# Start of a streaming-encoder block: norm rows broadcast by TensorE, and another order of the first five products

### Which function is being tuned?

```python
h = layer_norm(concat([meta, x], 1), ln_emb_g, ln_emb_b)          # the embedding norm
lower = cumsum(softmax(lb_logits, axis=0), axis=0)                # bounds, (2, 512)
q, f, i, g, bq, bk, bv, ga, gb = split(h @ w_in, ...)             # 512 x 5, 128 x 2, 1024 x 2 columns
q = silu(q); f = lb + (1 - lb) * sigmoid(f); k = 1 - f; v = i
A = gated_linear_recurrence(q, k, v, log(f))                      # chunks of 64, state runs over all tokens
A = rms_norm(A) * a_norm_g * silu(g)
B = sliding_window_attention_with_sinks(rope(bq), rope(bk), bv)   # window 128 and the 16 meta tokens
m = sigmoid(ga + b) * (A @ W_pa) + sigmoid(gb + b) * (B @ W_pb)
h = layer_norm(ALPHA * h + m @ W_o, ln1_g, ln1_b)
out = layer_norm(ALPHA * h + relu(h @ W_up) ** 2 @ W_down, ln2_g, ln2_b)[:, 16:]
```

### What was edited?

The norm's two rows (4 KB each) are loaded once into one partition by ScalarE's DMA queue. TensorE multiplies a column of ones with each half row, which gives it on 128 partitions in PSUM, and ScalarE copies it to the tables. The embedding norm of tile 0 waits for these copies, half by half. The units go own f, ext f, own i, ext i, q. x_ext is sent ahead of all granules, x_prior's first tile behind 8 of them. The bounds' table is laid out on the host, so its load is contiguous. Six warm-ups are issued and not ten, into another bank. Granule 9's low part goes from POOL to VectorE, and the calls of the engines are put in the new order.

```diff
-WARM_UP, KEEP_WARM = 10, 12
+WARM_UP, KEEP_WARM = 6, 12
...
-    UNITS.extend([("own_f", shared["f"]), ("own_i", shared["i"]), ("q", block("w_in", C_Q)), ("ext_f", shared["f"]),
-                  ("ext_i", shared["i"]), ("f0", shared["f"])])
+    UNITS.extend([("own_f", shared["f"]), ("ext_f", shared["f"]), ("own_i", shared["i"]), ("ext_i", shared["i"]),
+                  ("q", block("w_in", C_Q)), ("f0", shared["f"])])
...
-LO_POOL = [g for g in range(NG) if (g >= GATES and g % 4 == 3) or (MIX <= g < FFN + 4 and g % 2) or g == 9]
+LO_POOL = [g for g in range(NG) if (g >= GATES and g % 4 == 3) or (MIX <= g < FFN + 4 and g % 2)]
...
         x_tile(0)
-        sp.dma_start(ident[:, :], c_ident).then_inc(ident_in, 16)
-        sp.dma_start(lng[:, :], ln_emb_g.partition_broadcast(P)).then_inc(lng_in, 16)
-        sp.dma_start(lnb[:, :], ln_emb_b.partition_broadcast(P)).then_inc(lnb_in, 16)
-        for g in range(6):
-            granule(g)
         x_tile(1)
-        for g in range(6, 12):
+        for g in range(8):
             granule(g)
         x_tile(2)
-        with nc.allow_non_contiguous_dma(reason="small per-channel tables"):
-            sp.dma_start(lbl[:, :, :], lb_logits.rearrange("a (h p) -> p a h", p=P)).then_inc(small_in, 16)
+        for g in range(8, 12):
+            granule(g)
+        sp.dma_start(lbl[:, :, :], t_bounds).then_inc(small_in, 16)
...
+        pe.wait_ge(pool_ones, 1)
+        pe.wait_ge(rows_in, 32)
+        for half in range(2):
+            for row in range(2):
+                mm(ps[:, 4 + 2 * half + row, :], ones[0:1, :], norm_rows[0:1, row, HALF * half:HALF * (half + 1)], True, True
+                   ).then_inc(pe_rows, 1)
         pe.wait_ge(ident_in, 16)
-        warm(WARM_UP)
+        warm(WARM_UP, 0)
         transpose_tokens(0)
         tokens("own_f", 0)
+        pe.wait_ge(act_rows, 4)
+        tokens("ext_f", 1, META, after={0: transpose_own_f})
         tokens("own_i", 0)
-        act_took(pe, "own_f")
-        transpose4(6, lambda h: fpre[:, P * h:P * (h + 1)], pe_fT)
-        tokens("q", 0, after={1: lambda: transpose_tokens(1)})
-        tokens("ext_f", 1, META)
         transpose_tokens(2)
-        act_took(pe, "q")
-        transpose4(7, lambda h: qpre[:, P * h:P * (h + 1)], pe_qT)
         tokens("ext_i", 1, META)
-        tokens("f0", 2)
+        tokens("q", 0)
+        tokens("f0", 2, after={0: transpose_q})
...
# ScalarE
+        act.dma_start(norm_rows[0:1, 0, :], ln_emb_g.rearrange("(o n) -> o n", o=1)).then_inc(rows_in, 16)
+        act.dma_start(norm_rows[0:1, 1, :], ln_emb_b.rearrange("(o n) -> o n", o=1)).then_inc(rows_in, 16)
+        act.dma_start(ident[:, :], c_ident).then_inc(ident_in, 16)
+        for half in range(2):
+            for row, to in enumerate((lng, lnb)):
+                act.wait_ge(pe_rows, 2 * half + row + 1)
+                copy(to[:, HALF * half:HALF * (half + 1)], ps[:, 4 + 2 * half + row, :]).then_inc(act_rows, 1)
...
# VectorE, tile 0 and the calls up to the own tile's forget gate
-        dve.wait_ge(lng_in, 16)
         for half in range(2):
             hs = slice(HALF * half, HALF * (half + 1))
+            dve.wait_ge(act_rows, 2 * half + 1)
             link(V.scalar_tensor_tensor(xb[:, 0, hs], xb[:, 0, hs], mv[:, 0, 0:1], lng[:, hs], ALU.subtract, ALU.mult))
-            if half == 0:
-                dve.wait_ge(pool_rstd, 1)
-                dve.wait_ge(lnb_in, 16)
+            dve.wait_ge(pool_rstd, 1)
+            dve.wait_ge(act_rows, 2 * half + 2)
             V.scalar_tensor_tensor(xb[:, 0, hs], xb[:, 0, hs], rstd[:, 0:1], lnb[:, hs], ALU.mult, ALU.add
                                    ).then_inc((dve_h0, dve_h)[half], 1)
-        w_low(1)
         hT_low(0)
-        w_low(6)
         stats_x(1)
-        w_low(9)
+        w_low(2)
         norm_x(1)
+        w_low(4)
+        hT_low(1)
+        w_low(8)
+        stats_x(2)
+        norm_x(2)
+        w_low(10)
+        hT_low(2)
         w_low(12)
-        stats_x(2)
-        hT_low(1)
-        norm_x(2)
...
-        w_low(13)
-        hT_low(2)
-        w_low(14)
...
         V.tensor_tensor(pin[:, 0, :], ps[:, 7, :], qsig[:, :], ALU.mult).then_inc(dve_q, 1)
+        w_low(14)
         stats_x(3)
-        w_low(16)
         decayed_keys(0)
         forget(1)
+        w_low(16)
```

More of the change, by code:

```diff
@@ L134 @@
 MIX, FFN = BLOCKS.index(("w_proj_b", 0, 2, 0, HALF)), BLOCKS.index(("w_up", 0, 2, 0, HALF))
-LO_POOL = [g for g in range(NG) if (g >= GATES and g % 4 == 3) or (MIX <= g < FFN + 4 and g % 2) or g == 9]
+LO_POOL = [g for g in range(NG) if (g >= GATES and g % 4 == 3) or (MIX <= g < FFN + 4 and g % 2)]
 def build(nc, x_own, x_ext, x_prior, ln_emb_g, ln_emb_b, weights, b_gate, lb_logits, a_norm_g, sink, ln1_g, ln1_b,
-          ln2_g, ln2_b, c_ident, c_tri, c_mask, c_rope, c_valid, out):
+          ln2_g, ln2_b, c_ident, c_tri, c_mask, c_rope, c_valid, t_bounds, out):
     b_gate, a_norm_g, sink = b_gate[0], a_norm_g[0], sink[0]
@@ L198, in build @@
     fst = sb("fst", [P, HEADS, P], at=at_X)
+    norm_rows = sb("norm_rows", [1, 2, D], at=at_X + 8 * HALF)
     off = [at_X]
@@ L252, in build @@
     lbl = sb("lbl", [P, 2, HEADS])
+    ones = sb("ones", [1, P])
     lbd = sb("lbd", [P, HEADS])
@@ L286, in build @@
     x_in = [sem(f"x_in{i}") for i in range(3)]
-    lng_in, lnb_in, ident_in, small_in, const_in, lbrow_in = (sem(n) for n in (
-        "ln_emb_g_in", "ln_emb_b_in", "ident_in", "small_in", "const_in", "lbrow_in"))
+    rows_in, ident_in, small_in, const_in, lbrow_in = (sem(n) for n in (
+        "ln_emb_rows_in", "ident_in", "small_in", "const_in", "lbrow_in"))
+    pool_ones, pe_rows, act_rows = (sem(n) for n in ("pool_ones", "pe_ln_emb_rows", "act_ln_emb_rows"))
     w_landed = [sem(f"w_landed{i}") for i in range(SLOTS)]
@@ L458, in mm, with warm @@
             return nc.tensor.matmul(o, lhsT, rhs, start=start, stop=stop, skip_group_check=True)
-        def warm(count):
+        def warm(count, bank=7):
             for _ in range(count):
-                mm(ps[:, 7, 0:P], ident[:, :], ident[:, :], True, True)
+                mm(ps[:, bank, 0:P], ident[:, :], ident[:, :], True, True)
         def product(name, o, still, k_of, first=True, last=True, after={}):
@@ L517, in tokens @@
                 pe.wait_ge(dve_lo0, 1)
-                after = {1: tile_ready}
+                after = {1: lambda: (tile_ready(), transpose_tokens(1))}
             else:
@@ L580, in _, with transpose_own_f, transpose_q @@
         last_banks = [ps[:, 0, 0:HALF // 2], ps[:, 1, 0:HALF // 2]]
+        def transpose_own_f():
+            act_took(pe, "own_f")
+            transpose4(6, lambda h: fpre[:, P * h:P * (h + 1)], pe_fT)
+        def transpose_q():
+            act_took(pe, "q")
+            transpose4(7, lambda h: qpre[:, P * h:P * (h + 1)], pe_qT)
+        pe.wait_ge(pool_ones, 1)
[4 more added lines that the diff above has]
+                   ).then_inc(pe_rows, 1)
         pe.wait_ge(ident_in, 16)
-        warm(WARM_UP)
+        warm(WARM_UP, 0)
         transpose_tokens(0)
         tokens("own_f", 0)
+        pe.wait_ge(act_rows, 4)
+        tokens("ext_f", 1, META, after={0: transpose_own_f})
         tokens("own_i", 0)
-        act_took(pe, "own_f")
-        transpose4(6, lambda h: fpre[:, P * h:P * (h + 1)], pe_fT)
-        tokens("q", 0, after={1: lambda: transpose_tokens(1)})
-        tokens("ext_f", 1, META)
         transpose_tokens(2)
-        act_took(pe, "q")
-        transpose4(7, lambda h: qpre[:, P * h:P * (h + 1)], pe_qT)
         tokens("ext_i", 1, META)
-        tokens("f0", 2)
+        tokens("q", 0)
+        tokens("f0", 2, after={0: transpose_q})
         decay_sums(0)
@@ L882, in decays @@
             fn(eD[0:rows, :], ps[0:rows, 4, :], ACT.Exp).then_inc(act_eD, 1)
-        w_high(1)
+        act.dma_start(norm_rows[0:1, 0, :], ln_emb_g.rearrange("(o n) -> o n", o=1)).then_inc(rows_in, 16)
[5 more added lines that the diff above has]
+                copy(to[:, HALF * half:HALF * (half + 1)], ps[:, 4 + 2 * half + row, :]).then_inc(act_rows, 1)
         hT_high(0)
+        w_high(4)
+        hT_high(1)
+        w_high(5)
+        taken("own_f", fpre[:, :])
         w_high(8)
-        taken("own_f", fpre[:, :])
+        forget(0)
         w_high(10)
         taken("own_i", pv[:, :])
+        hT_high(2)
         w_high(12)
-        hT_high(1)
-        taken("q", qpre[:, :])
-        w_high(14)
         act.wait_ge(dve_lbd, 1)
@@ L897, in _ @@
         fn(oml[:, :], lbd[:, :], ACT.Sigmoid, scale=-1.0)
-        fn(lbrow[:, :], sg[:, :], ACT.Sigmoid)
-        fn(omlrow[:, :], sg[:, :], ACT.Sigmoid, scale=-1.0).then_inc(act_lb, 1)
+        fn(lbrow[:, :], fl[:, :], ACT.Sigmoid)
+        fn(omlrow[:, :], fl[:, :], ACT.Sigmoid, scale=-1.0).then_inc(act_lb, 1)
         act.wait_ge(pe_fT, 1)
+        act.wait_ge(pe_hT, 2)
         fn(fst[:, :, :].rearrange("p h n -> p (h n)"), ps[:, 6, :], ACT.Sigmoid).then_inc(act_fs, 1)
-        act.wait_ge(act_lb, 1)
```

(17 more changed lines are left out.)

### What did one profiled run look like?

How to read it: one execution, slowest core, us unless ns; L and a number is a source line. 1 busy time by engine, 2 the same in 40 slices (tenths; PEclk the granted TensorE clock), 3 DMA queues, 4 the chain that set the end, 5 groups by cost and what they waited for, 6 DMA issues and landing times.

```text
span 362.9 us, 4390 instructions; the slowest of 8 cores (355.9 to 362.9 us)
## 1 busy us (share of the span) xinstructions
PE 329.3 (91%) x1649; PEld 266.8 (74%) x1649; DVE 288.0 (79%) x344; ACT 205.0 (56%) x271; POOL 111.4 (31%) x74
## 2 busy tenths in 40 slices
PE   4598999989979999999999996876999999999991
PEld 4376558767868787878888884655888888888881
DVE  1788879998981858787316868897798998999985
ACT  1555766658441477555517986530667569657540
POOL 1013007900010001030202569763142364446221
PEclk9698999999998999999889889889888889898898
DMA  7998640545426100035999989656399999999911
GB/s 188 336 341 262 197 100 3 202 133 158 117 62 178 56 0 3 0 117 140 261 338 307 303 269 305 210 184 176 117 293 322 335 337 325 336 332 320 364 47 58
DMA packets 22628, 73.75 MB, mean 203 GB/s; under 512 B 4048, under 2 KB 4432, under 8 KB 22480
## 3 DMA queue, kind: packets, MB, share of 16 engines
q1 hardware_dynamic: 22608, 73.48, 63.8%
HBM read 72.39 MB, written 1.05 MB: 202 GB/s over the span
## 4 chain that ended last, share of the span: by engine, by line
PE 59%; DVE 24%; issue 5%; DMA 4%; POOL 3%; ACT 2%; SPq 2%; POOLq 0%; DVEq 0%
PE ps L458 56%; DVE w_lo L1086 5%; DMA w_raw<-in_weights 4%; DVE stats L1092 2%; PE ps L544 2%; DVE hT_lo L1123 2%; DVE xb L1099 2%; DVE ma L1424 1%; SPq L382 1%; POOL rstd L1560 1%; DVE fl L1140 1%; PE ps L538 1%; DVE kk L1147 1%; DVE sg L1133 1%; POOL w_lo L1554 1%
## 5 line engine op out<-in xcount | busy, mean ns | idle before, releaser
L1086 DVE TENSOR_TENSOR w_lo<-w_raw,w_hi 128x1024 fp32r<-128x1024 f32 x88 | 139.7, 1626 | 9.2 <-ACT w_hi L823 8.8
L823 ACT ACTIVATE w_hi<-w_raw 128x1024 fp32r<-128x1024 f32 x118 | 116.8, 1054 | 22.6 <-DMA w_raw<-in_weights 22.3
L458 PE MATMUL ps<-w_hi,hT_hi 128*128 128x512 f32 (+2 forms) x280 | 115.8, 413 | 5.5 <-ACT vwin L823 1.9
L1554 POOL TENSOR_TENSOR w_lo<-w_raw,w_hi 128x1024 fp32r<-128x1024 f32 x30 | 83.6, 2796 | 104.4 <-ACT w_hi L823 104.4
L458 PE MATMUL ps<-w_lo,hT_hi 128*128 128x512 f32 (+2 forms) x280 | 112.9, 403 | 0.0
L458 PE MATMUL ps<-w_hi,hT_lo 128*128 128x512 f32 (+2 forms) x280 | 112.5, 402 | 0.0
L458 PEld LDWEIGHTS ps<-w_hi,hT_hi 128*128 128x128 f32 (+1 forms) x280 | 54.7, 195 | 21.5 <-issue 6.3
L458 PEld LDWEIGHTS ps<-w_hi,hT_lo 128*128 128x128 f32 (+1 forms) x280 | 54.7, 195 | 13.0 <-issue 0.3
L458 PEld LDWEIGHTS ps<-w_lo,hT_hi 128*128 128x128 f32 (+1 forms) x280 | 54.8, 196 | 11.4 <-issue 0.3
L1559 POOL TENSOR_SCALAR rstd<-mv 128x1 f32<-128x1 f32 x11 | 3.8, 347 | 103.4 <-DVE mv L1094 83.6
L458 PE MATMUL ps<-w_hi,uT_hi 128*128 128x512 f32 (+1 forms) x68 | 27.7, 407 | 0.0
(11 more groups left out here) (216 smaller groups left out, 413.5 us busy)
## 6 DMA issues: line engine op xcount, KB each, us to landing
w_raw<-in_weights SPq DMA_DIRECT2D x118, 512.0 KB, 7.1
xb<-in_x_prior SPq DMA_DIRECT2D x7, 512.0 KB, 6.5
gates<-in_b_gate SPq DMA_DIRECT2D x1, 1024.0 KB, 6.3
lng<-in_ln_g SPq DMA_DIRECT2D x2, 512.0 KB, 9.0
lnb<-in_ln_b SPq DMA_DIRECT2D x2, 512.0 KB, 9.9
xb<-in_x_own SPq DMA_DIRECT2D x2, 256.0 KB, 3.5
lng<-in_ln_emb_g SPq DMA_DIRECT2D x1, 512.0 KB, 8.2
lnb<-in_ln_emb_b SPq DMA_DIRECT2D x1, 512.0 KB, 9.0
```

The costliest lines, as they stand in the source:

```text
L458: return nc.tensor.matmul(o, lhsT, rhs, start=start, stop=stop, skip_group_check=True)
L823: return fn(dst, src, ACT.Copy)
L1086: V.tensor_tensor(w_lo[:, s, :], w_raw[:, s, :], w_hi[:, s, :].bitcast(F32), ALU.subtract).then_inc(dve_wlo, 1)
L1554: G.tensor_tensor(w_lo[:, s, :], w_raw[:, s, :], w_hi[:, s, :].bitcast(F32), ALU.subtract).then_inc(pool_wlo, 1)
```

### How long did it take before?

| what | value |
|---|---|
| time, median of 3 runs | 364.65 us (362.54 to 364.82) |
| profiled execution, its own time | 364.66 us |
| profiled execution, span of its slowest core | 362.9 us (cores 355.9 to 362.9) |
| busy: TensorE, VectorE, ScalarE, POOL | 91%, 79%, 56%, 31% |
| busy from 0 to 10 us: TensorE, VectorE | 4.42, 1.60 us |
| busy from 50 to 55 us: TensorE, VectorE, and DMA rate | 5.00, 4.85 us, 0 GB/s |
| busy from 110 to 200 us: TensorE, VectorE | 89.68, 55.48 us |
| first norm table: size, issue to landing | 512 KB, 8.2 us |
| wide half of the norm (L1099), 8 times | 1608 ns each |

### What was expected?

The prediction took VectorE as the bound where the change acts; 7 us sooner, less 2.5 and 0.5 us, gave a 4 us gain carried to the end, with 360.6 us predicted, range 356.8 to 363.8 us.

### Did it help?

Slower: a run takes 1.5% more time than it did.

| | before | changed |
|---|---|---|
| time, median | 363.6 us (362.28 to 364.82, 4 runs) | 369.84 us (368.3 to 370.21, 4 runs) |
| ratio to before, 95% interval | | 1.0151 (1.0108 to 1.0193) |
| span of the slowest core in the profiled execution | 362.9 us | 366.5 us |
| cores in the profiled execution | 355.9 to 362.9 us | 364.4 to 366.5 us |

The change makes the kernel 1.5% slower. In some executions the cores of one die, or of both, run at a lower granted clock and take some per cent longer; the ratios in this document leave such executions out.

The account below looks back on a forecast made before the run.

Parts of the forecast that it names:

- VectorE is the bound where the change acts, and its lead is carried to the end.: From 48.41 us the waits are almost VectorE alone, TensorE only from 107.70 us; the 4 us gain lasts to the end.
- Two of the four broadcasts run slow and two fast, 5.3 us; then six warm-ups, 1.3 us; TensorE transposes from about 11 us.: Kernel start, TensorE: 512-column broadcasts take about 1.8 us each, half once the clock rises; a warm-up takes 0.44 us.
- strongest way to slower: Clock low through broadcasts, 9.9 us: transposes at 14 us, first product 2 us late, end 366.7 us; slower by over 1%: 0.09.
- The tile is normalised at about 10.8 us, 3 us sooner.: Kernel start, VectorE: own tile, finished at 13.87 us in the kernel before, is normalised at about 10.8 us.
- The first product at about 15.8 us, on a warm clock.: TensorE's first product, at 15.84 us before, hardly gains: extension-tile statistics precede the first low part on VectorE.
- Twelve low parts are done near 41 us, and the row of 49.54 us begins near 42.5 us.: VectorE: low parts at 1.2 us, three normalisations at about 4.5 us and transposed low parts done near 41 us, not 48.41.
- Low parts 12 and 13 are paid back behind the scan, 2.5 us.: VectorE: these two low parts now stand behind the scan, costing 2.5 us of the gain.
- The statistics of tile 3 begin near 53 us.: VectorE: the statistics that began at 56.95 us in the kernel before begin near 53 us.
- Gain: 7 - 2.5 - 0.5 = 4 us.: Whole forecast: 7 us gained, less 2.5 us for low parts 12 and 13 and 0.5 us more, carried to the end.
- the lead at noml: VectorE, ahead of the scan: the row that began at 49.54 us begins near 42.5 us, the gain's 7 us.

### Why was the prediction wrong?

The forecast was 360.6 us (356.8 to 363.8), a gain of 4 us; measured were 369.84 against 363.6 us, a ratio of 1.0151 (1.0108 to 1.0193).

The main cause of the loss is q's place in the order. With q moved from third to fifth place its copy comes at 51.9 us instead of 39.0 us. ScalarE's list has the copy of q, q's sigmoid, a table load and two high parts ahead of the logarithm of the own forget gate, so VectorE stands still for 4.83 us ahead of its scan of that gate, which starts at 58.2 us instead of 54.8 us. Behind the scan come two low parts (2.84 us) that VectorE did earlier in the kernel before. The mark for all this is POOL's reciprocal root for the norm of tile 3, which comes 5.8 us late. With q one place sooner and nothing else undone but where ScalarE takes ext i's values, the scan started at 54.2 us, this root came 4.0 us of the 5.8 us sooner, and the ratio fell to 1.0064 (1.0037 to 1.0092).

Behind q stands the first product, which comes 4.1 us late (19.84 against 15.70 us by the medians). From it to the end of q's transposes TensorE works without a wait, 19.80 to 54.38 us on the core shown. On all 24 traced cores with q fifth and that list the scan starts 37.9 to 39.2 us behind the first product, and where the first product came at 16.86 us, on one core with the tables loaded by DMA again, the scan came at 54.78 us, as early as before the change, and tile 3's root at 61.0 us and not at 64.4. So with q fifth the late first product is passed on in full, and with q fourth the same lateness (20.18 us) does not hold up the scan. The late scan takes both.

Point by point:

- "VectorE is the bound where the change acts, and its lead is carried to the end." The second half is right: the loss is 5.8 us at tile 3's root and 5.9 us at the ninth root, that of the last tile of prior tokens, and from there to the last root of all both kernels take about 200.7 us. The first half failed: ahead of the scan the changed kernel is bound by TensorE, with VectorE idle for 4.83 us.
- "Two of the four broadcasts run slow and two fast, 5.3 us; then six warm-ups, 1.3 us; TensorE transposes from about 11 us." Wrong in size. All four took 1.71 us, one behind the other, and the warm-ups 2.93 us; TensorE transposed from 13.72 us. The prediction's strongest way to slower had this sum, 9.9 us, and this start, near 14 us, but made too little of what followed.
- "The tile is normalised at about 10.8 us, 3 us sooner." It was 12.59 us, 1.3 us sooner, for the same reason.
- "The first product at about 15.8 us, on a warm clock." It came at 19.8 us, on a slow one. Late transposes, then the extension tile's statistics ahead of the first low part: TensorE waited 4.16 us, and on the core shown its first 12 matmuls came each 0.43 us. Putting the tables back to DMA with the new order moved the first product to 18.6 us, still behind a wait of 4.16 us, and brought 1.1 us at tile 3's root. So most of the lateness, 2.9 of 4.1 us, is there without the broadcasts and belongs to the new order on VectorE. No run put the first low part back ahead of the statistics.
- "Twelve low parts are done near 41 us, and the row of 49.54 us begins near 42.5 us." That row (noml, on VectorE) began at 48.27 us and the twelve were done at 46 us, so of the 7 us gained there by forecast 1.3 us came. The work was laid end to end. In the trace the own tile was finished 1.8 us later than forecast, and of the 33.4 us from there to 46.03 us VectorE was busy for 25.6 us and waited for 7.9 us, 2.86 us of that for the first transposed tile; its wait for the bounds, 1.41 us, comes on top.
- "Low parts 12 and 13 are paid back behind the scan, 2.5 us." This held, at 2.84 us.
- "The statistics of tile 3 begin near 53 us." They began at 63.36 us. The stretch of 7.4 us from noml to these statistics was taken over from the old profile, where the chain of waits shows VectorE only. It shows so because ScalarE's logarithm was not what VectorE waited for, with q's copy taken at 39.4 us. I did not place q's end in the new order and put its wait at nothing; it was 4.83 us. The changed kernel's pace, 32 us from the first matmul to q's copy (51.91 less 19.84), puts q's copy near 48 us even with my start at 15.8 us, which is well behind my 42.5 us for noml.
- "Gain: 7 - 2.5 - 0.5 = 4 us." Measured on the cores shown it is 1.3 - 2.84 - 4.83 = -6.4 us, from 56.95 to 63.36 us. Two terms failed, the lead at noml (1.3 us and not 7) and the wait for q (4.83 us and not nothing), and either of them alone is enough to turn the forecast gain into a loss.
- The broadcast by TensorE by itself neither costs nor brings time. Put alone into the kernel before it gave 365.86 us, ratio 1.0022 (0.9976 to 1.0067): the first product 0.8 us later, the scan 1.5 us sooner, the time the same.

Of the 5.8 us at tile 3's root, moving q one step gave back 4.0 us, and taking out the broadcasts with their warm-ups 1.1 us. Not tried was both together, so that the two add up is not shown, nor was an early first product with q fourth. Whether q third would be better still with the new order of loads was not tried either.

The Trainium skill bears on two of these durations. "FP8 and Floating Point Precision", section TensorE Precision Notes, says that true FP32 takes four passes through the array, and "TensorE: Matmul & The Clock Gate" (the section "Wait — 56ns, not 53.3ns?") that 512 columns take 426.7 ns per pass on the gated array; four of those are an estimate of 1.71 us. The trace agrees with 1.71 us per broadcast. "ScalarE: Activation LUTs", section What ACT_TABLE_LOAD costs, gives about 1283 ns for a table load. The trace agrees with 1.28 us. With the logarithm moved ahead of q in the changed kernel, at the price of two more such loads, the scan came 4.1 us sooner, but tile 3's root only 1.3 us.

### What carries over to other kernels?

A chain of waits shows which engine ended last in the old order, and says nothing of the short answers from other engines that happened to be ready. When units are reordered, place the end of every moved unit in the new order and follow all that stands behind it in each engine's fixed list: here a copy of q held up a logarithm that had nothing to do with q. Look at how the causes are chained: with q fifth the scan came 38 to 39 us behind the first product wherever that lay (16.86 to 20.68 us), and with q fourth the late first product did not hold it up. Count the buffers as well: a unit that runs later frees its slots later, and the loads behind it stop (0 GB/s for 10 us here; what this cost by itself is not shown).

### What did the runs show of the hardware that was not expected?

The broadcasts did not get faster while they ran: with one partition contracted and 512 columns, all four came at 1.71 us, 6.9 us on end, and the six warm-ups behind them at 2.93/6 = 0.49 us each. The granted clock of that stretch is shown as 1.00, so this column doesn't account for the spacing.

Kernels with the same head ran their first product at different rates. With the broadcasts put alone into the kernel before, core 4, the matmuls came each 0.23 us. In the changed kernel, core 0, where TensorE had been idle for 4.16 us, they came each 0.43 us, 12 of them, until 25 us. The stretch 20 to 25 us shows it in the granted clock, in this order (0.50 of full is the 1.2 GHz level):

```profile
20.00:25.00 5.00, 5.00 (x24) 4.12 (x23) 4.93 (x7) 4.94 (x7) 0.27 (x1) 1.00 1.00 333
```

```profile
20.00:25.00 5.00, 5.00 (x12) 3.78 (x13) 4.51 (x5) 0.05 (x1) 1.21 (x1) 0.50 1.01 338
```

The idle time is not shown to be the reason. On core 2 with the broadcasts alone the first product followed after 0.61 us of idle time, and its first eight matmuls still came each 0.43 us:

```profile
16.06 0.77 PE L458 MATMUL ps<-w_hi,hT_hi 128*128 128x512 f32 x1 [0.61 <-issue]
```

The changed kernel's core 0 was slow ahead of its wait too: eight transposes took 1.92 us at 13.72 us and 1.04 us at 40.49 us. And in the kernel before, core 2, the first eight matmuls also came each 0.43 us, after 0.80 us of idle time, at a granted clock of 0.56 from 15 to 20 us; on each of its cores at least the first seven were slow. So no cost beyond its 4.16 us is shown for the wait. The column doesn't show every slow stretch: on core 6 of the changed kernel it reads 1.00 from 20 to 25 us, while the matmuls came each 0.43 us until 23.55 us.

The Trainium skill, "TensorE: Matmul & The Clock Gate", section What's actually happening, says that the slow clock is the default and that activity releases it. The trace agrees in part. The changed kernel's core 0 starts at the slow pace and becomes faster, as the two durations of the transposes show, but it had been at work since 3.91 us when its transposes at 13.72 us were still slow.
